# Square sums of three norms pre-added on GpSimd, and a last token tile in two halves, in a two-layer decoder trunk

**Profile.** The page is one execution under the profiler, slowest core; times in us unless marked ns, Lnnn a source line. Parts: engine busy times, 40 slices in busy tenths (PEclk is TensorE's granted clock), DMA queues, the critical chain, the costliest instruction groups (busy, mean ns, idle before and its releaser), DMA issues.

```text
span 1775.4 us, 30207 instructions; the slowest of 8 cores (1769.9 to 1775.4 us)
## 1 busy us (share of the span) xinstructions
PE 1684.4 (95%) x9632; PEld 828.7 (47%) x9632; DVE 1257.8 (71%) x2048; ACT 996.4 (56%) x1719; POOL 181.5 (10%) x233
## 2 busy tenths in 40 slices
PE   5999999999999999999889999998799999999996
PEld 1454445444444444444456654664344444444442
DVE  4366526529996289973888887886689972699836
ACT  3752284228883078852366652665479850588723
POOL 0011101100000000000232221231000000000000
PEclk9999999999999999999999999999899999999998
DMA  8545544722212322242023242333022223222305
GB/s 216 108 60 85 101 88 60 115 52 36 37 29 33 52 36 43 35 98 35 1 57 59 57 68 43 52 58 58 1 48 36 33 34 49 39 45 33 48 10 190
DMA packets 45545, 103.99 MB, mean 59 GB/s; under 512 B 3728, under 2 KB 16016, under 8 KB 44752
## 3 DMA queue, kind: packets, MB, share of 16 engines
q0 software_dynamic: 23040, 68.17, 24.0%
q1 hardware_dynamic: 22352, 33.90, 7.1%
HBM read 159.59 MB, written 10.62 MB: 96 GB/s over the span
## 4 chain that ended last, share of the span: by engine, by line
PE 84%; DVE 7%; issue 4%; ACT 3%; DMA 2%; DVEq 0%; ACTq 0%; SPq 0%
PE pb L713 17%; PE pair L713 17%; PE pair L733 10%; PE pb L733 7%; PE pair L640 6%; PE pair L675 4%; PE pb L789 4%; PE pair L626 4%; PE pb L830 2%; PE pb L626 2%; PE pair L866 2%; PE pb L890 2%; PE pb L593 2%; PE pb L675 2%; DVE yT L1178 1%
## 5 line engine op out<-in xcount | busy, mean ns | idle before, releaser
L713 PE MATMUL pb<-yT,wslot 128*128 128x512 bf16 x1408 | 311.7, 379 | 1.0 <-DVE yT L1178 0.9
L713 PE MATMUL pair<-yT,wslot 128*128 128x512 bf16 x1408 | 311.4, 379 | 0.0
L1246 DVE SCALAR_TENSOR_TENSOR tu<-au,cst,tu 128x512 f32<-128x512 f32 x352 | 263.0, 747 | 16.4 <-ACT tu L1008 4.2
L1246 DVE SCALAR_TENSOR_TENSOR tg<-ag,cst,tg 128x512 f32<-128x512 f32 x352 | 262.3, 745 | 5.3 <-ACT tg L1008 4.9
L1053 ACT ACTIVATE pT<-pair 128x1024 bf16<-128x1024 f32 (+1 forms) x160 | 149.0, 937 | 128.8 <-PE pair L866 128.1
L713 PEld LDWEIGHTS pb<-yT,wslot 128*128 128x128 bf16 x1408 | 137.7, 98 | 167.9 <-issue 2.4
L713 PEld LDWEIGHTS pair<-yT,wslot 128*128 128x128 bf16 x1408 | 137.8, 98 | 166.0
L1419 POOL DMA_DIRECT2D wslot<-wts x148 | 83.3, 564 | 1251.6 <-PE pb L713 621.8
L924 ACT ACTIVATE sqb<-hT 128x512 bf16<-128x512 f32 x132 | 77.4, 622 | 216.0 <-DVE hT L1254 86.6
L1003 ACT ACTIVATE ag<-pair 128x512 f32<-128x512 f32 x88 | 52.7, 599 | 149.7 <-PE pair L713 149.3
L789 PE MATMUL pb<-yT,wslot 128*128 128x512 bf16 x512 | 126.4, 379 | 10.5 <-DVE r L1291 9.3
(11 more groups left out here) (137 smaller groups left out, 2386.3 us busy)
## 6 DMA issues: line engine op xcount, KB each, us to landing
wslot<-wts POOLq DMA_DIRECT2D x84, 512.0 KB, 5.4
wslot<-wts POOLq DMA_DIRECT2D x40, 256.0 KB, 3.8
wslot<-wts POOLq DMA_DIRECT2D x24, 352.0 KB, 4.3
hT<-xT SPq DMA_DIRECT2D x8, 1024.0 KB, 9.9
mrep<-maskrows SPq DMA_DIRECT2D x16, 384.0 KB, 8.9
outT<-hT SPq DMA_DIRECT2D x3, 2048.0 KB, 6.9
mrep<-maskrows SPq DMA_DIRECT2D x8, 512.0 KB, 6.1
wxd<-wts POOLq DMA_DIRECT2D x8, 352.0 KB, 8.7
```

The costliest lines, as they stand in the source:

```text
L713: mm = e.matmul(pb[bank], lhsT=wu[:, k, b, :], rhs=yT[:, k, ts(tt)], start=k == 0, stop=k == 7)
L1246: e.scalar_tensor_tensor(out=t[:, i, :], in0=a[:, lo:lo + 512], scalar=cw(l, chunk, k), in1=t[:, i, :], op0=ALU.mult, op1=ALU.add).then_in ...
```

**Timings so far.**

| what | us |
|---|---|
| median of 3 runs | 1778.75 (1778.25 to 1779.29) |
| profiled execution: time, span | 1776.96, 1775.4 |
| TensorE busy in the span | 1684.4 (95%) |
| VectorE, ScalarE busy | 1257.8 (71%), 996.4 (56%) |
| GpSimd busy | 181.5 (10%) |
| matmuls of L593 (sums of squares) | 160, 0.379 each |
| last 11 us of the span: TensorE busy, transfer engines' busy share | 0.0, 0.91 |

**Reference program.**

```python
h = x                                        # 2048 tokens x 1024, float32
for i in range(2):
    y = rms_norm(h, mix_norm[i])             # norms 0 and 1
    h = h + (gmlp_mixer(y) if i == 0 else moba_mixer(y))
    h = h + conv_ffn(rms_norm(h, ffn_norm[i]))   # norms 2 and 3
return rms_norm(h, final_norm)               # norm 4

def rms_norm(x, g):
    return x * rsqrt(mean(x * x, axis=-1) + EPS) * g
def conv_ffn(h):                             # 1024 -> 2 x 2816 -> 1024
    a = causal_depthwise_conv3(h @ w_up) + conv_b
    g, up = split(a)
    return (gelu(g) * up) @ w_down
```

**Patch.** In norms 1, 2 and 4 the square of chunk 0 goes to a float32 total, GpSimd adds the squares of chunks 1 to 4 to it, and writes the total with that of chunk 5 as bf16 into the ring; TensorE sums this one and chunks 6 and 7. ScalarE squares chunks 0 to 3 of all tiles first. For the final norm the last tile is cut into two of 256 tokens from chunk 4 on, products move up behind other groups, and there are nine stores, two of them for tile 2. In norm 0, ScalarE squares the even chunks of the second tile too, its sums come in two parts around the mixer's fourth group, and the reciprocal root stands ahead of that group's gelu.

```diff
-    return g != 0 or tt == 0 and c % 2 == 0
+    return g != 0 or tt < 2 and c % 2 == 0
 
 
 SQ = [(0, tt, c) for tt in TILES for c in CHUNKS]
-SQ += [(2, tt, c) for c in CHUNKS for tt in range(2)] + [(2, tt, c) for tt in (2, 3) for c in CHUNKS]
-SQ += [(g, tt, c) for g in (1, 3, 4) for tt in TILES for c in CHUNKS]
-SQ_SLOT = {k: n % 4 for n, k in enumerate(k for k in SQ if k[0] != 3)}
-SQ_BEFORE = {k: m for m, k in zip([k for k in SQ if k[0] != 3], [k for k in SQ if k[0] != 3][4:])}
+SQ += [(2, tt, c) for c in CHUNKS for tt in range(2)]
+for _g, _tiles in ((2, (2, 3)), (1, TILES), (3, TILES), (4, TILES)):
+    _first = 0 if _g == 3 else 4
+    SQ += [(_g, tt, c) for c in range(_first) for tt in _tiles]
+    SQ += [(_g, tt, c) for tt in (range(5) if _g == 4 else _tiles) for c in range(_first, 8)]
+
+
+ADDED = [(g, tt, c) for g, tt, c in SQ if g in (1, 2, 4) and 0 < c < 6]
+SUMMED = [(g, tt, c) for g, tt, c in SQ if g in (0, 3) or c > 4]
+RING = [(g, tt, c) for g, tt, c in SQ if g == 0 or g != 3 and c > 0]
+SQ_SLOT = {k: n % 4 for n, k in enumerate(RING)}
+SQ_BEFORE = dict(zip(RING[4:], RING))
 for _tt in TILES:
     for _c in CHUNKS:
         SQ_SLOT[3, _tt, _c] = _c
         if _tt:
             SQ_BEFORE[3, _tt, _c] = (3, _tt - 1, _c)
-NT = [(g, tt) for g in NORMS for tt in TILES]
-
-
-SUMS_BEHIND = {4: ((1, 6), (1, 7)), 5: ((0, 0), (0, 1)), 6: ((0, 2), (0, 3), (0, 4)), 7: ((0, 5),)}
-
-
-def tile_by_tile(tiles):
-
-    return [(dc, tt) for dc in range(4) for tt in tiles] + [(dc, tt) for tt in tiles for dc in range(4, 8)]
+STAT_ORDER = [(0, tt, c) for tt in TILES for c in CHUNKS]
+STAT_ORDER += [(2, 0, 5), (2, 0, 6), (2, 1, 5), (2, 1, 6), (2, 0, 7), (2, 1, 7)]
+STAT_ORDER += [(g, tt, c) for g, tt, c in SUMMED if (g, tt) in ((2, 2), (2, 3)) or g == 1]
+STAT_ORDER += [k for k in SUMMED if k[0] == 3] + [k for k in SUMMED if k[0] == 4]
+
+FIVE = range(5)
+
+
+def tiles_of(g):
+    return FIVE if g == 4 else TILES
+
+
+NT = [(g, tt) for g in NORMS for tt in tiles_of(g)]
+
+
+SUMS_BEHIND = {4: ((1, 6), (1, 7)), 5: (), 6: (), 7: ((0, 5),)}
+
+
+def tile_by_tile(tiles, last_tiles=None):
+
+    return [(dc, tt) for dc in range(4) for tt in tiles] + [(dc, tt) for tt in last_tiles or tiles for dc in range(4, 8)]
+
+
+
+FINAL_BEHIND = {(dc, tt): (tt - 1, cs) for tt in (1, 2) for dc, cs in ((5, (0, 1, 2)), (6, (3, 4, 5)), (7, (6, 7)))}
+FINAL_BEHIND.update({(6, 3): (2, (0,)), (7, 3): (2, (1, 2)), (4, 4): (2, (3, 4)), (5, 4): (2, (5,)), (6, 4): (2, (6,))})
...
+    def total(g, tt, c=0):
+
+        if g == 4 and tt >= 3 and c >= 4:
+            return acc[:, 3, 256 * (tt - 3):256 * (tt - 2)]
+        return t1[:, tt % 2, :] if g == 2 else acc[:, tt, :]
...
-            if c == 0 and g == 3:
+            first = c == (0 if g in (0, 3) else 5)
+            if first and g == 3:
                 pe_take(e, "stat", tt)
-            elif c == 0 and tt >= 2:
+            elif first and tt >= 2:
                 e.wait_ge(rs_ln.sem, rs_ln.at[g, tt - 2])
-            if act_squares(g, tt, c):
+            if (g, tt, c) in ADDED:
+                e.wait_ge(sq_added.sem, sq_added.at[g, tt, c])
+            elif act_squares(g, tt, c):
                 e.wait_ge(sq_act.sem, sq_act.at[g, tt, c])
             else:
                 e.wait_ge(sq_dve.sem, sq_dve.at[g, tt, c])
             if (g, tt, c) == (0, 0, 0):
                 e.wait_ge(setup.sem, setup.at["ones"])
-            e.matmul(bank, lhsT=ones[:, :], rhs=(sqb3 if g == 3 else sqb)[:, SQ_SLOT[g, tt, c], :], start=c == 0,
+            n = width(g, tt)
+            e.matmul(bank[:, 0:n], lhsT=ones[:, :], rhs=(sqb3 if g == 3 else sqb)[:, SQ_SLOT[g, tt, c], 0:n], start=first,
                      stop=c == 7).then_inc(stat_mm.sem, 1)
...
-                if half == 0 and vb == 0 and ch % 4 == 0:
-                    pe_sums(e, 0, ch // 4, CHUNKS)
+                if half == 0 and (vb, ch) == (0, 0):
+                    pe_sums(e, 0, 0, CHUNKS)
+                if half == 0 and vb == 0 and ch in (3, 4):
+                    pe_sums(e, 0, 1, range(4) if ch == 3 else range(4, 8))
...
-            if half == 0 and dc >= 1:
-                pe_sums(e, 2, tt, (dc - 1,))
+            if half == 0 and dc == 7:
+                pe_sums(e, 2, tt, (5, 6))
...
-            e.wait_ge(stat_mm.sem, stat_mm.at[SQ_BEFORE[g, tt, c]])
+            before = SQ_BEFORE[g, tt, c]
+            if before in ADDED and before[2] < 5:
+                e.wait_ge(sq_added.sem, sq_added.at[before])
+            else:
+                e.wait_ge(stat_mm.sem, stat_mm.at[before])
 
     def act_square(e, g, tt, c):
         wait_h(e, g, tt, c)
+        if g in (1, 2, 4) and c == 0:
+
+            if g == 2 and tt >= 2:
+                e.wait_ge(sq_added.sem, sq_added.at[2, tt - 2, 5])
+            e.activation(out=total(g, tt), in_=hT[:, c, ts(tt)], func=AF.Square).then_inc(sq_act.sem, 1)
+            return
         square_slot_free(e, g, tt, c)
-        e.activation(out=(sqb3 if g == 3 else sqb)[:, SQ_SLOT[g, tt, c], :], in_=hT[:, c, ts(tt)], func=AF.Square).then_inc(sq_act.sem, 1)
+        e.activation(out=(sqb3 if g == 3 else sqb)[:, SQ_SLOT[g, tt, c], 0:width(g, tt, c)], in_=hT[:, c, cols_of(g, tt, c)],
+                     func=AF.Square).then_inc(sq_act.sem, 1)
...
-                    if half == 0 and (vb, ch) in ((0, 4), (2, 0), (3, 0)):
+                    if half == 0 and (vb, ch) in ((0, 3), (2, 0), (3, 0)):
+                        if vb == 0:
+                            for c in (0, 2, 4, 6):
+                                act_square(e, 0, 1, c)
                         act_rsqrt(e, 0, max(1, vb))
...
+        act_squares_by_tile(e, 1 if l == 0 else 4, TILES)
+
+    def act_squares_by_tile(e, g, tiles):
+        for c in range(4):
+            for tt in tiles:
+                act_square(e, g, tt, c)
+        for tt in FIVE if g == 4 else tiles:
+            for c in range(4, 8):
+                act_square(e, g, tt, c)
+            act_rsqrt(e, g, tt)
...
+                g = 4 if (l, G) == (1, 1) else 1
+                cols = cols_of(g, tt, dc)
+                e.tensor_tensor(out=hT[:, dc, cols], in0=pb[banks[m % len(banks)]][:, 0:width(g, tt, dc)], in1=hT[:, dc, cols],
+                                op=ALU.add).then_inc(dn_add.sem, 1)
+                if g == 4:
+                    dve_y(e, 4, *FINAL_BEHIND.get((dc, tt), (0, ())))
+                    continue
                 if G == 1 and dc == 4 and tt >= 2:
                     dve_y(e, 1 if l == 0 else 4, tt - 2, (6, 7))
                 if G == 1 and dc >= 5 and tt >= 1:
                     dve_y(e, 1 if l == 0 else 4, tt - 1, {5: (0, 1), 6: (2, 3), 7: (4, 5)}[dc])
-        dve_y(e, 1 if l == 0 else 4, 2, (6, 7))
-        if l == 1:
+        if l == 0:
+            dve_y(e, 1, 2, (6, 7))
+        else:
+            dve_y(e, 4, 2, (7,))
             dve_y(e, 4, 3, CHUNKS)
+            dve_y(e, 4, 4, CHUNKS)
...
+        def add_square(g, tt, c):
+
+            e.wait_ge(sq_act.sem, sq_act.at[g, tt, c])
+            if (g, tt, c) != ADDED[0]:
+                e.wait_ge(sq_added.sem, sq_added.at[g, tt, c] - 1)
+            square = sqb[:, SQ_SLOT[g, tt, c], 0:width(g, tt, c)]
+            e.tensor_tensor(out=square if c == 5 else total(g, tt, c), in0=total(g, tt, c), in1=square, op=ALU.add).then_inc(sq_added.sem, 1)
+
+        def add_squares(g, tiles, cs):
+            for c in cs if cs[0] == 1 else ():
+                for tt in tiles:
+                    add_square(g, tt, c)
+            for tt in tiles if cs[0] == 4 else ():
+                for c in cs:
+                    add_square(g, tt, c)
...
+        for c in CHUNKS:
+            load_through(("Wo%d" % c, 0))
+            if 0 < c < 6:
+                for tt in range(2):
+                    add_square(2, tt, c)
...
+        add_squares(2, (2, 3), (1, 2, 3))
         load_through(("Wup0_0", 0))
+        add_squares(2, (2, 3), (4, 5))
         load_through(("Wd0_1_0", 0))
         e.wait_ge(tap.sem, tap.at[0, 1, 43, "u0"])
         load_rest("Wd0_1_%d", 0, wxd, 4)
+        add_squares(1, TILES, (1, 2, 3))
         load_through(("Wqk0", 0))
+        add_squares(1, TILES, (4, 5))
...
+        add_squares(4, TILES, (1, 2, 3))
+        add_squares(4, FIVE, (4, 5))
...
+    STORES = [(0, slice(0, 8)), (1, slice(0, 8)), (2, slice(0, 5)), (2, slice(5, 8)), (3, slice(0, 8))]
+    STORES += [(4, slice(c, c + 2)) for c in (0, 2, 4, 6)]
...
+        for tt, cs in STORES:
+            e.wait_ge(y_dve.sem, y_dve.at[4, tt, cs.stop - 1])
+            cols = cols_of(4, tt)
+            e.dma_start(out=out_d[cs, :, cols].rearrange("c p t -> p c t"), in_=hT[:, cs, cols]).then_inc(out_done.sem, 16)
```

More of the change, by code:

```diff
@@ L402, in build_nc @@
     r2 = alloc("r2", [128, 2, 512], F32, at=late)
+    acc = alloc("acc", [128, 4, 512], F32, at=late)
     an = alloc("an", [128, 2, 2, 2, 128], BF16, at=late + 4096)
@@ L445, in build_nc @@
     cos_in = sig("cos_in", [0], 16)
-    out_done = sig("out_done", range(7), 16)
```

(57 more changed lines are left out.)

**Forecast.** The prediction took TensorE to bound the kernel where the change acts: 1778.75 - 13.0 (sums removed) - 5.0 (end) - 0.5 = 1760.2 us. It forecast 1760 us, between 1756 and 1766; faster 0.94, same 0.03, slower 0.03.

**Outcome.** Change in run time: -0.91%.

The changed kernel takes 1762.8 us where the kernel before took 1778.5 (medians of four runs each); the ratio is 0.9909, 95% interval 0.9895 to 0.9922, about 16 us less. In some executions one die ran at a lower granted clock (near 0.81 in one of these four), and the ratios and the other times here leave such executions out; the three others of the changed kernel took 1760.1 to 1763.2 us, with a median of 1762.4.

What follows compares the result with a forecast made beforehand.

Steps and rivals of the forecast that it cites:

- Sixty sums of 0.216 us each, 13 us: Norms 1, 2 and 4: 12 tiles x 5 full-width summing matmuls leave TensorE's stream, 60 x 0.216 = 13.0 us less.
- Waits for squares, about 1 us: Some tiles stop for a square just before a sum; taking those squares early may give another 1 us.
- GpSimd's adds fit between the groups: Last down projection: 62 adds of about 1.3 us; one fits per 2.37 us group, the last has two groups' lead.
- The end, 5 us less: After the last matmul: most of the third tile's store about 5 us earlier; final piece lands near 11 us, not 16.2.
- the last product: End of the kernel before: placed at 1759.3, with 4.19 MB of stores ending at 1775.4, 12.3 us at full transfer speed.
- the half tile's worth at the end: Final norm: a half tile last, about 0.36 us a product, lets the final piece leave some 7 us after the last matmul.
- Norm 0's second tile, even: Start: the second tile's squares split, but its sums wait for ScalarE's place in the queue; even within 0.5 us.
- The strongest way to the other side: GpSimd's adds, slowed beside VectorE, about 3 us late at 12 tiles' last sums: TensorE loses 36, wins 18, 1797 us; slower 0.03.

**Why the prediction was right, and which term failed.**

The forecast was 1760 us, between 1756 and 1766, faster with 0.94. It came out at 1762.8 us. The main cause is the one it named, the matmuls that no longer stand in TensorE's stream. That the total came so close is luck in part: waits that were removed gave about 4 us more than forecast, a half tile that was to cost nothing ahead of the end cost 4.0, and attention, which was left out of the sum, was 3 us longer.

- **Sixty sums of 0.216 us each, 13 us: right, and the main cause.** With the removed matmuls put back as idle copies, everything else of the change in place, the kernel took 12.1 us more (ratio to before 0.9977 instead of 0.9909): three quarters of the gain. The first three projections with sums grew by exactly 2.16, 2.16 and 4.32 us, 10 x 0.216 and 20 x 0.216. TensorE is busy from group to group there, and no gap is left in which a sum would be free. The last projection grew by 2.13 us only, as TensorE waits for squares there.
- **Waits for squares, about 1 us: right in kind, too small.** With the matmuls back, the second output projection is still 0.51 us and the first layer's down projection 2.23 us shorter than before. With the adds on GpSimd and the early squares alone, the last projection is as much shorter as that one (6.55 us), so it has the same 2.23, taken to split alike: 5.0 us in all. Before, ScalarE squares six chunks in a row at a tile's turn (3.21 us) and TensorE waits 1.13 us for one of them; chunks 0 to 3 of all tiles are now squared early, and that burst is gone. Early squares and adds were not tried apart.
- **GpSimd's adds fit between the groups: half right.** They take 1.2 to 1.4 us on average, and TensorE hardly ever waits for one (1.1 us, once, behind the last group). What the forecast did not see is VectorE. Beside two adds, three final products take 3.87 us instead of 2.06, the adds to hT come late behind them, the squares after these, and TensorE waits 1.14 and 1.57 us for squares of two tiles. The forecast gave the products no price beside the adds; with two behind a group instead of three, both waits are gone.
- **The end, 5 us less: right there, and given back just ahead of it.** From the last projection's last weight load to the end of the span the changed kernel takes 12.9 us, where it took 17.8: 4.85 us. (What the forecast calls the last product, at 1759.3, is the last group's add to hT. Its 4.19 MB in 12.3 us, as fast as the transfer engines go, are 341 GB/s on average; slices of 1 us in the trace of before reach 380 to 406.) But the last projection, tile by tile, takes 43.8 us with the last token tile cut in two and the products in threes, and 39.8 with the adds on GpSimd alone. The kernel with the adds alone is therefore as fast as the whole change (ratios 0.9903 and 0.9909). The step that failed is that the sum counted the half tile's worth at the end and set its price in the stretch before, with the new order of products that it came with, at zero; it measured 4.0 us. With two products behind a group instead of three, 2.8 of them come back and the kernel takes about 1759 us. The other 1.2 us stay with the half groups and their sums (41.0 against 39.8 us) and were not taken apart further.
- **Attention was left out of the sum, as untouched.** It took 431.5 us after and 428.3 before in the profiled executions (median core); single cores took 426 to 435 us over all six. Three pieces of it vary. From the first head's gate to its first turned output takes 10.3 to 10.4 us where TensorE keeps 2.4 GHz, and 11.6 to 13.3 where it is granted 1.2 GHz for a while. Before, two cores of eight met that, after, all eight, and with six sums (1.3 us) more ahead of attention, four. Between the fourth and the fifth head's gate some cores take up to 6 us more than others; on one of them VectorE, and TensorE behind it, waits for mask rows to land. From the last head's gate on it takes 78 to 85.5 us. That clock alone does not decide the whole: with the matmuls put back all eight cores met it, and attention took 428.6 us.
  Nor does that figure clear the rest of the change, as it comes from the fastest of seven executions. Averaged over all cores and all times kept, the span is 1773.2 us before, 1767.1 with the matmuls put back and 1757.0 after. The stages other than start and attention got 8.0 us shorter in the first step and 10.8 in the second, by the profiled executions; the spans, 6.1 and 10.2. So, by this estimate, start and attention together took some 2 us more than before with the matmuls put back, and hardly more again without them. Whether adds, buffers or the shifted moment do that stays open.
- **Norm 0's second tile, even: not settled.** The start is 1.0 us longer by the medians (95.7 and 96.7 us), less than the cores differ among themselves. Three other kernels with the same split had 95.9, 96.1 and 96.8 us, and the one with the adds alone, its norm 0 as before, 95.9.

The strongest way to the other side, that GpSimd's adds come 3 us late at each tile and cost 36 us, did not happen: what GpSimd's adds wait for is ScalarE's squares, so it is not behind, and TensorE waits for an add once, for 1.1 us. A weaker form of it is what cost 2.8 us, through VectorE and not through GpSimd's own lateness.

GPSIMD Engine Reference, section "Key points", in the Trainium skill says that GpSimd shares its SBUF interfaces with VectorE and names VectorE instructions with two SBUF inputs among those that contend with it. The trace agrees: the final products, with hT and rs both in SBUF, go from 0.69 us each (2.06 for three) to 1.29 (3.87) beside the adds, while the adds to hT, with one input in PSUM, stay at 0.69 (the one at 1731.84, inside an add of GpSimd that takes its usual 1.16).

**What to carry to other kernels.**

Where an engine runs without gaps, as TensorE does here, each instruction taken out of its stream is worth its price in the chain of waits (0.216 us here, not the 0.379 us that a single one lasts), and work moved to an idle engine is free only if the engines beside it are not slowed by it. Before moving elementwise work to GpSimd, look at what VectorE does at the same moments, and keep its products with two inputs in SBUF short there: here two behind a group cost TensorE no wait, three cost it 1.1 and 1.6 us. A shorter end is to be counted together with the stretch that prepares it, and a stage that a change does not touch can still differ by some us from core to core and run to run (attention, 426 to 435 us), so that one profiled execution does not price it.

**What was not expected of the hardware.**

A product on VectorE slows to almost twice its time beside an add on GpSimd, and the add slows too, from 1.16 us to 1.28 and 1.42. SBUF — State Buffer, section "Who interferes with whom", in the Trainium skill has a VectorE instruction with two SBUF inputs contend with a GpSimd instruction that reads SBUF, and calls the ports that they share an exclusive lock. The trace comes near a lock held for the whole instruction: two adds of 1.16 and three products of 0.69 us would take 4.4 us one after another, and they took the 3.9 us from 1721.0 to 1724.9.

TensorE's granted clock fell to 0.5 (1.2 GHz) during or soon behind an idle time of 2.3 us at the first head's gate, on some cores and in some executions and not in others, with the same work in front of it: 10 us around the gate are granted 0.83 on one core and 1.00 on another of the same execution.
